# Attention epilogues moved into the matmul loop of the following pass

## The diff under test

The epilogue becomes a closure in a list, with a count of steps. Each step of the next pass's loop counts all closures down, and one that reaches zero is issued there: after 4 steps for f and MLA; for differential heads the row sums and reciprocals after 3 steps and the rest after 12. A pass that is shorter leaves the rest to the pass after it; closures that are two passes old are issued when a pass begins, and every phase flushes the list at its end. The reciprocal of f and MLA, and the sum of the two accumulators of a differential head, stay at the pass's end. `rec`, `accA` and `accB` get a second buffer.

```diff
+    def defer(self, steps, fn):
+        self.deferred.append([steps, fn, self.pass_id])
+    def begin_pass(self):
+        self.pass_id += 1
+        run = [it for it in self.deferred if it[2] <= self.pass_id - 2]
+        self.deferred = [it for it in self.deferred if it[2] > self.pass_id - 2]
+        for it in run:
+            it[1]()
+    def tick(self):
+        if not self.deferred:
+            return
+        run = []
+        keep = []
+        for it in self.deferred:
+            it[0] -= 1
+            (run if it[0] <= 0 else keep).append(it)
+        self.deferred = keep
+        for it in run:
+            it[1]()
...
     def attn_pass(...):
+        self.begin_pass()
...
             if pend is not None:
                 emit_pv(pend)
+            self.tick()
...
     # f units (aug_head_chunk, for MLA, in the same way)
-                    r_ = rec[0]
+                    r_ = rec[npass % 2]
                     P.op("vector", ... e.reciprocal(out=o, in_=i), reads=[Oacc], writes=[r_])
-                    pb = self.ps[6]
-                    self.mm(pb, ..., self.c_ones_f, ..., r_, r_.ap[64:65, :], True, True)
-                    self.copy("scalar", recB, recB.ap[0:64, :], pb, pb.ap[0:64, :])
                     o_ = ob[npass % 2]
-                    self.tt("vector", o_, ..., Oacc, ..., recB, ..., ALU.mult)
-                    self.store(...)
+                    def fin(...):
+                        pb = self.ps[6]
+                        self.mm(pb, ..., self.c_ones_f, ..., r_, r_.ap[64:65, :], True, True)
+                        self.copy("scalar", recB, recB.ap[0:64, :], pb, pb.ap[0:64, :])
+                        self.tt("vector", o_, ..., Oacc, ..., recB, ..., ALU.mult)
+                        self.store(dst, o_, o_.ap[0:64, :])
+                    self.defer(4, fin)
...
     # differential heads
                     if used[1]:
-                        self.tt("vector", accA, accA.ap, accA, accA.ap, accB, accB.ap, ALU.add)
+                        self.tt("vector", aA, aA.ap, aA, aA.ap, aB, aB.ap, ALU.add)
...
+                    def fin1(aA=aA):
+                        for sub_j in range(2):
+                            sacc = self.psum(0, 4)
+                            self.mm(sacc, sacc.ap[0:1, :], self.c_ones_f, ..., aA, ..., True, True)
+                            r_ = rec[sub_j]
+                            P.op("vector", ... e.reciprocal(out=o, in_=i), reads=[sacc], writes=[r_])
+                            if sub_j == 1:
+                                self.ts("vector", r_, ..., neg_lam[0:1, :], ALU.mult, extra_reads=[lam])
+                    def fin2(...):
+                        for sub_j, Oacc in ((0, O0), (1, O1)):
+                            r_ = rec[sub_j]
+                            pb = self.psum(0, 4)
+                            self.mm(pb, pb.ap, self.c_ones_f, ..., r_, r_.ap[0:1, :], True, True)
+                            self.copy("scalar", recB, recB.ap, pb, pb.ap)
+                            self.tt("vector", on[sub_j], ..., Oacc, Oacc.ap, recB, recB.ap, ALU.mult)
+                        self.tt("gpsimd", oa, ..., on[0], ..., on[1], ..., ALU.add)
+                        self.act(osq, osq.ap, oa, oa.ap, AF.Square)
+                        pz = self.psum(0, 4)
+                        self.mm(pz, pz.ap, self.c_ones_bf, ..., osq, osq.ap, True, True)
+                        self.act(orstd, orstd.ap, pz, pz.ap, AF.Ln, ...)
+                        self.act(orstd, orstd.ap, orstd, orstd.ap, AF.Exp, scale=-0.5)
+                        self.stt(o_, ..., orstd, orstd.ap, ALU.mult, ALU.mult, extra_reads=[sub])
+                        self.store(dst, o_, o_.ap)
+                    self.defer(3, fin1)
+                    self.defer(12, fin2)
```

More of the change, by code:

```diff
@@ L196, in __init__ @@
         self.nsp = 0
+        self.deferred = []
+        self.pass_id = 0
         self.psn = 0
@@ L219, in psum, with flush_deferred @@
         return self.ps[i]
+    def defer(self, steps, fn):
[17 more added lines that the diff above has]
+            it[1]()
+    def flush_deferred(self):
+        while self.deferred:
+            d = self.deferred
+            self.deferred = []
+            for it in d:
+                it[1]()
     def mm(self, out_t, out_ap, lhsT_t, lhsT_ap, rhs_t, rhs_ap, start, stop):
@@ L358, in phase_init @@
                 self.copy("vector", self.c_memT, dst, ps, ps.ap.rearrange("p (j t) -> p j t", j=4))
+        self.flush_deferred()
         P.barrier()
@@ L794, in phase_even_attn @@
         ob = [A.alloc(512, BF16, "ob%d" % i) for i in range(2)]
-        accA = A.alloc(1024, F32, "accA")
-        accB = A.alloc(1024, F32, "accB")
+        accAs = [A.alloc(1024, F32, "accA%d" % i) for i in range(2)]
+        accBs = [A.alloc(1024, F32, "accB%d" % i) for i in range(2)]
         mask2 = A.alloc(4 * 1024, F32, "mask2")
@@ L849, in phase_even_attn, with fin @@
                                    v_, lambda kt, v_=v_: v_.ap[:, kt * 129: kt * 129 + 65], 65, 0.125, Oacc, kl, ptiles=pts, ssb=ssb)
-                    r_ = rec[0]
+                    r_ = rec[npass % 2]
                     P.op("vector", lambda e, o=r_.ap[64:65, :], i=Oacc.ap[64:65, :]: e.reciprocal(out=o, in_=i), reads=[Oacc], writes=[r_])
-                    pb = self.ps[6]
-                    self.mm(pb, pb.ap[0:64, :], self.c_ones_f, self.c_ones_f.ap[64:65, 0:64], r_, r_.ap[64:65, :], True, True)
-                    self.copy("scalar", recB, recB.ap[0:64, :], pb, pb.ap[0:64, :])
                     o_ = ob[npass % 2]
-                    self.tt("vector", o_, o_.ap[0:64, :], Oacc, Oacc.ap[0:64, :], recB, recB.ap[0:64, :], ALU.mult)
-                    self.store(oT[4 + h // 2, (h % 2) * 64:(h % 2) * 64 + 64, t0:t0 + 512], o_, o_.ap[0:64, :])
+                    def fin(Oacc=Oacc, r_=r_, o_=o_, dst=oT[4 + h // 2, (h % 2) * 64:(h % 2) * 64 + 64, t0:t0 + 512]):
+                        pb = self.ps[6]
+                        self.mm(pb, pb.ap[0:64, :], self.c_ones_f, self.c_ones_f.ap[64:65, 0:64], r_, r_.ap[64:65, :], True, True)
+                        self.copy("scalar", recB, recB.ap[0:64, :], pb, pb.ap[0:64, :])
+                        self.tt("vector", o_, o_.ap[0:64, :], Oacc, Oacc.ap[0:64, :], recB, recB.ap[0:64, :], ALU.mult)
+                        self.store(dst, o_, o_.ap[0:64, :])
+                    self.defer(4, fin)
                 else:
                     self.load(q_, q_.ap, dq[h, :, t0:t0 + 512])
+                    if h == 0 and qc == 0:
+                        self.flush_deferred()
                     pb4 = 4 + 2 * (npass % 2)
@@ L865, in phase_even_attn @@
                         kts.append((4 * qc + o, (mask2, mask2.ap[:, o * 1024:(o + 1) * 1024])))
+                    aA, aB = accAs[npass % 2], accBs[npass % 2]
                     used = self.attn_pass_dual(
@@ L870, in phase_even_attn @@
                         v_, lambda kt, j_, v_=v_: v_.ap[:, kt * 129: kt * 129 + 128], 128, 0.125, O0, O1, kts,
-                        accs=(accA, accB), ptiles=pts, ssb=ssb)
+                        accs=(aA, aB), ptiles=pts, ssb=ssb)
                     if used[1]:
-                        self.tt("vector", accA, accA.ap, accA, accA.ap, accB, accB.ap, ALU.add)
[L874 to L890, removed]
@@ L891, in phase_even_attn @@
-                    o_ = ob[npass % 2]
-                    self.stt(o_, o_.ap, oa, oa.ap, sub.ap[:, 1:2], orstd, orstd.ap, ALU.mult, ALU.mult, extra_reads=[sub])
-                    self.store(oT[h, :, t0:t0 + 512], o_, o_.ap)
+                        self.tt("vector", aA, aA.ap, aA, aA.ap, aB, aB.ap, ALU.add)
+                    o_ = ob[npass % 2]
+                    def fin1(aA=aA):
+                        for sub_j in range(2):
+                            sacc = self.psum(0, 4)
+                            self.mm(sacc, sacc.ap[0:1, :], self.c_ones_f, self.c_ones_f.ap[:, 0:1], aA, aA.ap[:, sub_j * 512:(sub_j + 1) * 512], True, True)
+                            r_ = rec[sub_j]
+                            P.op("vector", lambda e, o=r_.ap[0:1, :], i=sacc.ap[0:1, :]: e.reciprocal(out=o, in_=i), reads=[sacc], writes=[r_])
+                            if sub_j == 1:
+                                self.ts("vector", r_, r_.ap[0:1, :], r_, r_.ap[0:1, :], neg_lam[0:1, :], ALU.mult, extra_reads=[lam])
@@ new lines, in fin2 @@
+                    def fin2(O0=O0, O1=O1, o_=o_, dst=oT[h, :, t0:t0 + 512]):
+                        for sub_j, Oacc in ((0, O0), (1, O1)):
+                            r_ = rec[sub_j]
+                            pb = self.psum(0, 4)
+                            self.mm(pb, pb.ap, self.c_ones_f, self.c_ones_f.ap[0:1, 0:128], r_, r_.ap[0:1, :], True, True)
+                            self.copy("scalar", recB, recB.ap, pb, pb.ap)
+                            self.tt("vector", on[sub_j], on[sub_j].ap, Oacc, Oacc.ap, recB, recB.ap, ALU.mult)
```

(20 more changed lines are left out.)

## The program it belongs to

```python
def _causal_attn(q, k, v, scale, logf_cum=None):
    ...
        s = jnp.einsum('bqhd,bkhd->bhqk', qi, k).astype(jnp.float32) * scale
        ...
        s = jnp.where(kpos[None, :] <= tq[:, None], s, -jnp.inf)
        p = jax.nn.softmax(s, axis=-1).astype(v.dtype)
        return jnp.einsum('bhqk,bkhd->bqhd', p, v)
def _even_mixer(xn, w_in, b_f, lam, subln, w_out, layer_idx, pos):
    ...
    o1 = _causal_attn(aq[:, :, :, 0], ak[:, :, :, 0], av, sc)
    o2 = _causal_attn(aq[:, :, :, 1], ak[:, :, :, 1], av, sc)
    oa = (o1.astype(jnp.float32) - lam_full * o2.astype(jnp.float32)).astype(xn.dtype)
    oa = _rms(oa, subln) * (1.0 - lam_init)
    ...
    of = _causal_attn(fq.reshape(...), fk.reshape(...), fv.reshape(...), FOX_DIM ** -0.5, cum)
```

## Baseline

| | |
|---|---|
| median of 6 runs | 70384.09 us (70087.16 to 70627.91) |
| profiled execution | 70522.27 us, span 70520.7 us (slowest core) |
| TensorE matmul busy | 43131.3 us, 61% |
| VectorE busy | 27335.8 us, 39% |
| ScalarE busy | 24932.8 us, 35% |
| GpSimd busy | 7470.4 us, 11% |
| mean granted TensorE clock, by core | 0.724 to 0.729 |

### Profiler output for the unedited kernel

How to read it: one execution, slowest core, us unless ns; L and a number is a source line. 1 busy time by engine, 2 the same in 40 slices (tenths; PEclk the granted TensorE clock), 3 DMA queues, 4 the chain that set the end, 5 groups by cost and what they waited for, 6 DMA issues and landing times.

```text
span 70520.7 us, 663504 instructions; the slowest of 8 cores (70019.5 to 70520.7 us)
## 1 busy us (share of the span) xinstructions
PE 43131.3 (61%) x183300; PEld 17181.2 (24%) x183300; DVE 27335.8 (39%) x30057; ACT 24932.8 (35%) x28359; POOL 7470.4 (11%) x7240
## 2 busy tenths in 40 slices
PE   6676556775344555775877755558644445567667
PEld 3221111652011111222732211117310111112246
DVE  2225665223554444123222256742245444432232
ACT  1554442111233444551215544421112333445412
POOL 2001231013000000000030022310310000000000
PEclk7777766777556666777987776779865666677788
DMA  3000001112000000002120000021210000000111
GB/s 100 14 9 9 9 4 51 47 44 55 5 4 4 3 3 6 12 9 79 32 70 9 11 9 6 4 70 36 61 31 4 4 3 3 3 10 10 35 62 60
DMA packets 1112273, 1757.08 MB, mean 25 GB/s; under 512 B 321248, under 2 KB 693600, under 8 KB 1103264
## 3 DMA queue, kind: packets, MB, share of 16 engines
q1 hardware_dynamic: 885568, 1096.21, 5.8%
q0 software_dynamic: 223104, 618.40, 3.1%
HBM read 1096.05 MB, written 618.14 MB: 24 GB/s over the span
## 4 chain that ended last, share of the span: by engine, by line
PE 43%; DVE 26%; ACT 16%; issue 9%; DMA 4%; POOL 2%; DVEq 1%; ACTq 1%; SPq 0%; POOLq 0%
PE psall L223 42%; DVE arena L232 8%; ACT arena L546 5%; DVE arena L1149 4%; ACT arena L1340 3%; DVE arena L245 2%; DVE arena L1343 2%; ACT arena L606 1%; ACT arena L228 1%; DVE arena L507 1%; DVE arena L237 1%; DVE arena L878 1%; DVE arena L1384 1%; DVE arena L851 1%; POOL arena L232 1%
## 5 line engine op out<-in xcount | busy, mean ns | idle before, releaser
L223 PE MATMUL psall<-arena 128*128 128x256 bf16 (+6 forms) x182004 | 42850.6, 398 | 26346.1 <-DVE arena L232 6266.6
L223 PEld LDWEIGHTS psall<-arena 128*128 128x128 bf16 (+5 forms) x182004 | 16963.1, 108 | 52128.8 <-issue 47655.1
L232 DVE TENSOR_TENSOR arena<-psall,arena 128x256 bf16<-128x256 f32 (+7 forms) x8496 | 4803.8, 569 | 14497.6 <-PE psall L223 9389.6
L546 ACT ACTIVATE arena<-psall 128x1024 bf16<-128x1024 f32 x7680 | 7656.5, 1023 | 2251.0 <-PE psall L223 2159.7
L232 POOL TENSOR_TENSOR arena<-arena 128x1024 f32<-128x1024 f32 (+5 forms) x2688 | 4591.6, 1708 | 28614.1 <-DVE arena L232 24798.9
L232 DVE TENSOR_TENSOR arena<-arena 128x1024 f32<-128x1024 f32 (+3 forms) x4246 | 6199.5, 1460 | 1593.3 <-ACT arena L606 467.9
L250 ACT COPY arena<-psall 64x512 f32<-64x512 f32 (+2 forms) x1888 | 1096.6, 581 | 13795.3 <-PE psall L223 12523.2
L542 DVE TENSOR_TENSOR arena<-psall,arena 128x1024 f32<-128x1024 f32 x1024 | 1234.6, 1223 | 10044.7 <-PE psall L223 10036.4
L1343 DVE TENSOR_TENSOR arena<-arena 128x1024 bf16<-128x1024 bf16 x4352 | 3014.8, 693 | 5399.8 <-ACT arena L1340 4742.4
L608 ACT ACTIVATE arena<-psall 128x1024 bf16<-128x1024 f32 x3840 | 3830.2, 1022 | 1625.8 <-PE psall L223 1248.2
L1340 ACT ACTIVATE arena<-psall 128x1024 bf16<-128x1024 f32 x3840 | 3817.2, 1026 | 1419.0 <-PE psall L223 1363.5
(11 more groups left out here) (67 smaller groups left out, 12339.1 us busy)
## 6 DMA issues: line engine op xcount, KB each, us to landing
arena<-xT SPq DMA_DIRECT2D x144, 2048.0 KB
xT<-arena POOLq DMA_DIRECT2D x80, 2048.0 KB, 8.6
arena<-xT SPq DMA_DIRECT2D x128, 1024.0 KB
xT<-arena POOLq DMA_DIRECT2D x128, 1024.0 KB, 5.0
arena<-ffn_w SPq DMA_DIRECT2D x248, 512.0 KB
arena<-oT SPq DMA_DIRECT2D x64, 1024.0 KB
oT<-arena POOLq DMA_DIRECT2D x768, 64.0 KB, 1.9
arena<-x SPq DMA_DIRECT2D x64, 512.0 KB
```

The costliest lines, as they stand in the source:

```text
L223: lambda e: e.matmul(out_ap, lhsT=lhsT_ap, rhs=rhs_ap, start=start, stop=stop),
L232: self.P.op(eng, lambda e: e.tensor_tensor(out=out_ap, in0=a_ap, in1=b_ap, op=op), reads=[a_t, b_t], writes=[out_t])
L546: P.op("scalar", lambda e, o=pt.ap, i=pair_ap: e.activation(out=o, in_=i, func=AF.Exp, scale=scale), reads=[pa, pb], writes=[pt])
```

## A guess before measuring

No engine full around the change; passes paced by ScalarE and TensorE (f, MLA) or VectorE (differential). Savings of 2,030 us in f and MLA plus 850 us in differential heads sum to 2,880 us: 67,500 us, between 66,300 and 68,700 us.

## Measured

Run time went down by 4.0%.

The kernel after takes 67548.51 us (median of 10 runs, 67350.76 to 67848.03), against 70372.59 us (median of 20 runs) before: 2,824 us less. Some executions fall into a slower state, with a lower granted clock on some cores; over fast runs alone the ratio is 0.9604, with a 95% interval of 0.9587 to 0.9621. The forecast was 67,500 us.

What follows compares the result with a forecast made beforehand.

Steps and rivals of the forecast that it cites:

- the wait: f and MLA boundaries: TensorE's standstill of 3.68 us behind each of 512 reciprocals goes, 1,884 us in all.
- the clock: After f and MLA boundaries: an earlier return of the granted clock to 1.00 gives 0.3 us each, 150 us in all.
- f and MLA: 2,030 us forecast: f and MLA boundaries: the vanished TensorE wait and the earlier clock return together save some 2,030 us.
- the broadcast matmul and the copy: f and MLA epilogues: still paid, now inside the loop, at about the price they had outside.
- Differential heads: 850 us forecast: Differential epilogues, 22.62 us each: 128 of them save 6.6 us each, 850 us.
- the 9.30 us of VectorE work: Differential epilogues: VectorE's busy time stays on the path wherever put, as VectorE is busy 40.87 of 44.70 us amid a pass.
- the other 13.3 us: Differential epilogues, the time beside VectorE's 9.30 us: half expected to be saved, 6.6 us each.
- the second part's chain: Differential loop: a chain across four engines stops TensorE and ScalarE; VectorE runs through at most four waiting buffers.
- The other side: Differential chains cost 22 us more in each of 128; matmul and copy eat f/MLA's gain: about 73,200 us; chance of slower 0.03.

## Afterwards

### Why the prediction was right

**The main cause.** Before the change TensorE stood still at each of 512 f and MLA boundaries until VectorE had finished a reciprocal of 3.35 us, and only then began the scores of the next pass: 1,884 us by the waits. After it these waits are 14 us. With this wait put back alone, and all the rest of the epilogue still deferred, in a kernel cut to layer 0's attention and layer 1's MLA, the f stage (128 passes, first to last reciprocal) rose by 535 us and the MLA stage by 633 us, where the change had saved 403 to 410 and 607 to 634 us a stage. Filling the wait with matmuls whose result is not used did not help (+64 us in f and -31.5 us in MLA): what cost was that the next scores started late. In MLA this holds against the clock too, which rose from 0.77 to 0.80 or more (cores 0, 1, 4 and 5) without giving the time back; in f it stayed at 0.73, so there the clock's part is not told apart.

**f and MLA: 2,030 us forecast, 2,053 us by the stages.** The sum was right, two of its terms were not. The prediction gave the wait 1,884 us and the clock 150 us, and said that the broadcast matmul and the copy would cost the same inside the loop as outside. With the wait put back alone, the stages rose by 535 (f) and 633 us (MLA), for two of each 2,336 us in place of 2,034. And they ended above the kernel before, f by 124 us (about 1.0 us a boundary) and MLA by 32 us, within what its cores differ by; for two of each some 310 us in place of nothing, a lower clock in f included (0.74 against 0.77). The two misses have opposite signs and nearly cancel, so that the sum came out this close was luck. The clock itself went to MLA and hardly to f: f had 0.77 in both stages before, 0.76 and 0.79 after; MLA went from 0.75 and 0.79 to 0.88 and 0.87 and saved 1.7 us more a boundary than f, 429 us in two stages (254 intervals). Some 25 us of these are the stretches at 0.81 that four cores had in layer 1's MLA before and none after.

**Why f and MLA differ.** They run the same loop, with 70 rows in f's score matmuls and 96 in MLA's. With f padded to 96 rows and MLA cut to 70, f took 3,343.5 us at a clock of 0.87 and MLA 3,563.5 us at 0.78; unexchanged they took 3,553.5 and 3,374.5 us. At either level of the clock a score matmul took the same time in the trace with both counts (378 ns at 1.00; 630 ns with 70 rows and 631 ns with 96 at 0.50), so about 200 us of each stage hang on how long the clock was at half, and that on the rows: 26% of the stage with 96 rows in f, 44% with 70 in MLA. The Trainium skill ("TensorE: Matmul & The Clock Gate", section "What's actually happening") says that the gate has two states, 1.2 and 2.4 GHz, and follows how busy TensorE has been of late. The traces agree in part: the two come and go within passes (a mean of 0.59 after an f boundary before the change, 1.00 across one after it), but some stretches on some cores ran at a third level, 0.81. The section does not speak of rows; here two stages with 8,950 matmuls each, of the same columns, differed by 0.87 against 0.78 with the rows alone.

**Differential heads: 850 us forecast, 795 us by the stages.** The prediction left the 9.30 us of VectorE work in an epilogue where they were and expected back half of the other 13.3 us, 6.6 us, with a reason for a loss but no working for its size. It was 6.3 us, but not from there alone. In layer 0 (63 intervals) VectorE's idle time went from 5,233.3 - 3,657.3 = 1,576 us to 4,838.4 - 3,549.3 = 1,289 us, 4.6 us an interval and a third of the 13.3 us. The other 1.7 us come from its busy time, 108 us less at the same instructions, which the prediction had nowhere. Most of that, 88 us, lies in the additions of the probabilities (line 232 before, 263 after; count, then busy us and mean ns):

```profile
L232 DVE TENSOR_TENSOR arena<-arena 128x1024 f32<-128x1024 f32 x1469 | 2738.0, 1864 | 720.4 <-ACT arena L606 231.5 <-ACT arena L608 230.1 <-DVE arena L232 184.8
L263 DVE TENSOR_TENSOR arena<-arena 128x1024 f32<-128x1024 f32 x1468 | 2649.7, 1805 | 746.9 <-ACT arena L646 297.0 <-ACT arena L644 231.2 <-DVE arena L263 150.8
```

In these traces such an addition takes 1.23 us on the mean where GpSimd adds or copies nothing at the same time and 2.08 us where it does; 1,102 of the 1,469 overlapped before and 987 of the 1,468 after. So the epilogue's work stayed on VectorE, as forecast, but that 6.6 us met 6.3 us was in part luck.

What eats the rest is only partly what the prediction named. It had the second part's chain (broadcasts, products, norm) stop the loop; in the trace ScalarE starts no exponential for 10.39 us there. But the first part stops it too, for 9.39 us, since its two row sums hold score banks until both reciprocals, 6.56 us together, have read them. This is read from the timeline of one pass; kernels without one part or the other were not run, so the price of each part alone stays open.

**The other side** (chains that stop the loop in the score banks and in ScalarE and cost 22 us more for each differential epilogue) had the mechanism right: both stops are there, 9.39 and 10.39 us. But they stand in place of the 22.62 us that the whole epilogue had taken with the loop at rest, and do not come on top of them. Nor did the small matmul and copy eat what the wait had cost in f and MLA: 2,053 us were left.

### What to carry to other kernels

Where an engine executes in order, look for the one instruction at a boundary that makes it wait for a slow result, and issue the next unit's independent work ahead of it: here the scores of the next pass ahead of a broadcast that needs a reciprocal of 3.35 us. What is moved into the loop is not free: it stops an in-order engine again where its inputs or its banks are not ready, so give deferred work buffers that the loop does not use (not tried here). Check the whole by stages, as equal sums can hide opposite errors.

### What the runs showed of the hardware that was not expected

The granted clock of TensorE depended on how many rows the matmuls use, at equal columns and counts: 0.87 with 96 rows in f (26 of them zeros) against 0.78 with 70, and 0.78 with 70 rows in MLA against 0.87 with 96 (0.82 on a core with stretches at the third level told below). That holds for the kernels without the wait; with it the two stages were closer in spite of their rows, 0.77 in f against 0.79 in MLA (layer 3) before the change, and 0.74 against 0.77 (cores 0, 1, 4 and 5) with the wait put back. Padding f's contraction from 70 to 96 rows with zeros took 210 us off a stage of 3,553.5 us. Keeping TensorE busy with 8 more score matmuls of 70 rows in each f wait left the clock at 0.73, where it had been 0.74; the same with 96 rows in MLA raised it from 0.77 to 0.80 or more (cores 0, 1, 4 and 5). The clock had a third level, 0.81, that came to some cores of a die and not to others: in one MLA stage cores 2, 3, 6 and 7 spent 19 to 27% at it and took 3,407 to 3,441 us, cores 0, 1, 4 and 5 at most 1.4% and 3,328 to 3,342 us. An addition of 128x1024 on VectorE took 1.23 us alone and 2.08 us beside an addition or copy of GpSimd.
